# A mixed block on one core: one of eight expert products streams its input's high and low halves as one 512-column operand

**Profile.** One profiled execution on the slowest core, in us unless ns is written; L12 is line 12 of the kernel. 1 busy time (PEld: TensorE's weight loads), 2 busy tenths in 40 slices (PEclk: granted clock), 3 DMA queues, 4 the chain that ended last, 5 costly groups with the idle time before them and its releaser, 6 DMA issues.

```text
span 3286.1 us, 62941 instructions
## 1 busy us (share of the span) xinstructions
PE 3202.2 (97%) x22922; PEld 2863.6 (87%) x22922; DVE 1683.1 (51%) x3023; ACT 1487.9 (45%) x1984; POOL 2467.5 (75%) x1096
## 2 busy tenths in 40 slices
PE   8999889999999999998899999999999999999999
PEld 7888778988888888897789999998888888888888
DVE  3267546522222222587665958777712775158600
ACT  5465544544444454444454553443444334433433
POOL 6721255888888888875587887787898779887887
PEclk9999999999999999999999999999999999999999
DMA  6554203555555555652355555555555555555555
GB/s 225 186 161 134 72 16 132 191 190 190 187 190 189 175 185 189 198 169 90 104 187 172 181 184 167 167 180 173 172 192 185 173 172 186 188 182 170 172 195 167
DMA packets 158764, 553.25 MB, mean 168 GB/s; under 512 B 18000, under 2 KB 24288, under 8 KB 158496
## 3 DMA queue, kind: packets, MB, share of 16 engines
q1 hardware_dynamic: 152208, 541.37, 49.9%
q0 software_dynamic: 3248, 6.77, 0.9%
q10 hardware_dynamic: 3168, 3.15, 0.3%
HBM read 548.33 MB, written 2.88 MB: 168 GB/s over the span
## 4 chain that ended last, share of the span: by engine, by line
PE 78%; issue 7%; DVE 6%; POOL 6%; ACT 1%; DMA 1%; POOLq 0%; ACTq 0%; DVEq 0%; SPq 0%
PE ps L675 38%; PE ps L677 19%; PE ps L663 15%; POOL wl L569 6%; PE ps L894 2%; PE ps L1146 1%; DVE wl L1693 1%; DVE qhl L1675 1%; DVE from_u L2291 1%; DVE arena L1771 0%; ACT wh L1252 0%; DMA xT<-x 0%; PE ps L742 0%; DMA raw<-w_z 0%; POOL xT L650 0%
## 5 line engine op out<-in xcount | busy, mean ns | idle before, releaser
L569 POOL TENSOR_TENSOR wl<-raw,wh 128x1024 fp32r<-128x1024 f32 x980 | 2364.0, 2419 | 564.6 <-ACT wh L1252 563.0
L1252 ACT ACTIVATE wh<-raw 128x1024 fp32r<-128x1024 f32 (+1 forms) x1034 | 1085.6, 1053 | 1482.5 <-PE ps L677 1131.0
L675 PE MATMUL ps<-uhl,wh 128*128 128x512 f32 x2688 | 939.2, 396 | 12.3 <-DVE uhl L1675 11.1
L677 PE MATMUL ps<-uhl,wl 128*128 128x256 f32 x2688 | 747.6, 278 | 0.0
L663 PE MATMUL ps<-uhl,wh 128*128 128x256 f32 x4000 | 742.2, 288 | 5.3 <-POOL wl L569 2.1
L663 PEld LDWEIGHTS ps<-uhl,wh 128*128 128x128 f32 x4000 | 631.3, 194 | 14.0 <-issue 5.9
L675 PEld LDWEIGHTS ps<-uhl,wh 128*128 128x128 f32 x2688 | 504.8, 188 | 133.4 <-DVE wl L1693 11.4
L663 PE MATMUL ps<-uhl,wl 128*128 128x256 f32 x2000 | 569.1, 285 | 0.0
L675 PE MATMUL ps<-ehl,wh 128*128 128x512 f32 x1536 | 551.4, 400 | 0.0
L677 PEld LDWEIGHTS ps<-uhl,wl 128*128 128x128 f32 x2688 | 506.0, 188 | 0.1
L1684 DVE TENSOR_REDUCE ps<-ps 128x256 f32<-128x512 f32 x168 | 117.4, 699 | 637.3 <-PE ps L677 636.5
(11 more groups left out here) (350 smaller groups left out, 3607.9 us busy)
## 6 DMA issues: line engine op xcount, KB each, us to landing
raw<-w_u SPq DMA_DIRECT2D x256, 512.0 KB, 3.2
raw<-w_v SPq DMA_DIRECT2D x256, 512.0 KB, 3.2
raw<-w_gu SPq DMA_DIRECT2D x176, 512.0 KB, 4.3
raw<-w_down SPq DMA_DIRECT2D x80, 512.0 KB, 3.2
raw<-w_out SPq DMA_DIRECT2D x64, 512.0 KB, 3.2
raw<-w_z SPq DMA_DIRECT2D x54, 512.0 KB, 4.1
raw<-w_in SPq DMA_DIRECT2D x52, 512.0 KB, 3.2
raw<-w_qkv SPq DMA_DIRECT2D x48, 512.0 KB, 3.3
```

The lines of the kernel that those rows point to most:

```text
L569: pool.tensor_tensor(wl[:, slot, 0:width], raw[:, slot, 0:width], wh[:, slot, 0:width].bitcast(F32), ALU.subtract).then_inc(lo_ready, 1)
L675: pe.matmul(bank(b).rearrange("p (n t) -> p n t", n=2), wh[:, slot, at], both, start=first and c == 0, stop=False, skip_group_check=True)
L677: ins = pe.matmul(bank(b)[:, 0:T], wl[:, slot, at], high, start=False, stop=last and c == kt - 1, skip_group_check=True)
L1252: act.activation(wh[:, slot, 0:width], raw[:, slot, 0:width], ACT.Copy).then_inc(hi_ready, 1)
```

**Starting point.**

- median of 3 runs: 3287.42 us (3287.07 to 3293.27)
- the profiled execution: 3287.91 us, its span 3286.1 us
- TensorE busy: 3202.2 us, 97% of the span
- GpSimd busy: 2467.5 us, 75%
- VectorE busy: 1683.1 us, 51%
- ScalarE busy: 1487.9 us, 45%
- mean granted TensorE clock: 0.992

**Task.**

```python
def peer(xn, peer_w_q, peer_sub_keys, peer_u, peer_v):
    ...                                   # 8 heads pick 16 of 16384 experts for each token; gates = softmax(vals)
        u_sel = jnp.take(peer_u, ec, axis=0)
        h = jnp.einsum("cd,chkd->chk", xc, u_sel)
        a = jax.nn.gelu(h, approximate=False) * gc
        v_sel = jnp.take(peer_v, ec, axis=0)
        return jnp.einsum("chk,chkd->cd", a, v_sel)
```

**Modification.** u1 uses `pair_unit` as u2 and u3 do. Its tiles alternate between PSUM banks 0 and 1 as before, now with both halves of 256 columns. VectorE adds the halves of each tile into a new buffer `SUMS` in SBUF (two tiles of 256 columns at the end of the arena), in program order among the gate groups: after the second unit of a tile, ahead of the gate of the same place. gelu reads the sum from `SUMS`. TensorE may reuse a bank when its halves are added (`exp_sum`), no longer when gelu has read it. After the last gate group, the sums of tiles 28 to 31 take turns with the eight `expert_low` pieces, two behind each sum. The counts that later stages wait for shift accordingly; the rest is unchanged.

```diff
--- before.py
+++ after.py
@@ -423,6 +423,9 @@
 
         e_pair = EHL_PAIR + [last_pair]
 
+        SUMS = view(arena, E0 + E1, 2, T)
+        assert E0 + E1 + 2 * T <= ARENA
+
         def e_hi(q, j, n=1):
 
             if q < NQ - 1:
@@ -1168,16 +1171,18 @@
                 for j in range(4):
                     if first and q == 0 and j < 2:
                         pe.wait_ge(sub_ev, j + 1)
+                    elif first and q == 1 and j < 2:
+                        pe.wait_ge(u_ev, QJ + j - 1)
                     elif first and q >= 2 and j < 2:
                         pe.wait_ge(res_ready, (2 + q) * DT + j - 1)
                     else:
-                        pe.wait_ge(*((u_ev, i * (4 * span) + (QJ * q + 4 * k + j - 1)) if q < 2 else
-                                     (exp_sum, i * (4 * span) + (QJ * (q - 2) + 4 * k + j - 1))))
+                        pe.wait_ge(*((u_ev, i * (4 * span) + (4 * k + j - 1)) if q == 0 else
+                                     (exp_sum, i * (4 * span) + (QJ * (q - 1) + 4 * k + j - 1))))
                     for n in range(2):
                         g = BASE[f"u{q}"] + 8 * k + 2 * j + n
                         ready = i * (8 * span) + (g + 1)
-                        if q < 2:
-                            ins = unit(bank(4 * (1 - q) + j % 2)[:, 0:T], ready, g % RING,
+                        if q == 0:
+                            ins = unit(bank(4 + j % 2)[:, 0:T], ready, g % RING,
                                        lambda c: uh[:, UKT * n + c, :], lambda c: ul[:, UKT * n + c, :],
                                        first=n == 0, last=n == 1)
                         else:
@@ -1189,10 +1194,8 @@
             def experts_out(q, i, k=0, span=1, turn=None, first=False, last=False):
 
                 for d in range(2):
-                    if first and q == 0:
-                        pe.wait_ge(u_ev, QJ * 2 + d - 1)
-                    elif first and q < NQ - 1:
-                        pe.wait_ge(exp_sum, QJ * q + d - 1)
+                    if first and q < NQ - 1:
+                        pe.wait_ge(exp_sum, QJ * (q + 1) + d - 1)
                     else:
                         pe.wait_ge(res_ready, i * (2 * span) + ((3 + q) * DT + 2 * k + d - 1))
                     for s in range(V_U):
@@ -1595,7 +1598,7 @@
                         .then_inc(sub_ev, 1)
 
             def u_bank(q, j):
-                return 4 * (1 - q) + j % 2 if q < 2 else 4 + j
+                return 4 + (j if q else j % 2)
 
             def gelus(q, i, round_turn=None, rounds={}):
 
@@ -1605,11 +1608,13 @@
                         round_experts(round_turn, rounds[j])
                         round_experts(round_turn, rounds[j] + 1)
                     ahead(g, i, 8)
-                    if q < 2:
+                    if q == 0:
                         act.wait_ge(w_used, i * 8 + (g + 2))
                     else:
-                        act.wait_ge(exp_sum, i * 4 + (QJ * (q - 2) + j + 1))
-                    act.activation(HB[q][:, bass.ds(i * 4 + j, 1), :], ps[:, u_bank(q, j):u_bank(q, j) + 1, 0:T], ACT.Gelu)\
+                        act.wait_ge(exp_sum, i * 4 + (QJ * (q - 1) + j + 1))
+                    b = u_bank(q, j)
+                    act.activation(HB[q][:, bass.ds(i * 4 + j, 1), :],
+                                   SUMS[:, j % 2:j % 2 + 1, :] if q == 1 else ps[:, b:b + 1, 0:T], ACT.Gelu)\
                         .then_inc(u_ev, 1)
 
             def round_experts(q, k):
@@ -2300,17 +2305,30 @@
                         expert_low(lows_of, 2 * j)
                         expert_low(lows_of, 2 * j + 1)
 
+            def sum_and_gate(i, slots, k=0, span=1, groups=0, last=False):
+
+                for at in range(8 * span):
+                    if at % 2:
+                        j, n = at % 8 // 2, k + at // 8
+                        dve.wait_ge(w_used, i * (8 * span) + (BASE["u1"] + 8 * n + 2 * j + 2))
+                        dve.wait_ge(u_ev, i * (4 * span) + (QJ + 4 * n + j - 1))
+                        add_halves(SUMS[:, j % 2, :], j % 2).then_inc(exp_sum, 1)
+                    if at in slots:
+                        m = slots.index(at)
+                        gate(0, i, groups + m, PER, more=not last or m < len(slots) - 1)
+
             dve.wait_ge(u_ev, QJ)
             one_hots(0, 0, 0)
-            for m in range(len(FIRST_SLOTS)):
-                gate(0, 0, m)
+            sum_and_gate(0, FIRST_SLOTS)
             with dve.Fori(0, 2) as i:
-                for m in range(PER):
-                    gate(0, i, len(FIRST_SLOTS) + m, PER)
-            for m in range(len(LAST_SLOTS)):
-                gate(0, 2, len(FIRST_SLOTS) + m, PER, more=m < len(LAST_SLOTS) - 1)
-            for k in range(8):
-                expert_low(0, k)
+                sum_and_gate(i, PAIRED_SLOTS, 1, SPAN, len(FIRST_SLOTS))
+            sum_and_gate(2, LAST_SLOTS, 1, SPAN, len(FIRST_SLOTS), last=True)
+            for j in range(4):
+                dve.wait_ge(w_used, BASE["u1"] + 56 + 2 * j + 2)
+                dve.wait_ge(u_ev, QJ + 28 + j - 1)
+                add_halves(SUMS[:, j % 2, :], j % 2).then_inc(exp_sum, 1)
+                expert_low(0, 2 * j)
+                expert_low(0, 2 * j + 1)
 
             def add_out(q, i, d, k=0, span=1):
 
```

**Outcome.** New time over old: 1.0025, so close to no change.

| | before | after |
|---|---|---|
| median of 20 runs each | 3287.42 us | 3294.90 us (3287.79 to 3301.22) |
| ratio, with its 95% interval | | 1.0025 (1.0019 to 1.0031) |
| the profiled execution | 3287.91 us, span 3286.1 | 3294.14 us, span 3292.3 |
| mean granted TensorE clock | 0.992 | 0.990 |

What follows compares the result with a forecast made beforehand. The prediction took TensorE to bound the kernel; stream -4.4, start +2.4, later eights +1.0 and end +8.1 gave +7.1 us, 3295.0 against the profiled 3287.91, stated as 3294.5 us for the median, range 3289.0 to 3300.

Steps and rivals of the forecast that it cites:

- The end: End of u1: quarter 1's one-hots stand behind four sums and eight low pieces, so TensorE waits 8.1 us in v0.
- Rival 1: Low pieces behind tiles 28 to 31: VectorE keeps pace, the wait is 3.1 us, time 3289.5 us; chance 0.12.
- the sum: All predicted terms over the whole kernel together: +7.1 us.
- The stream: u1's matmuls in pair form: two units and a group take 6.03 us, saving 4.4 us, bounds 3.8 and 7.2.
- Rival 3: u1's matmuls save nothing, a weight tile still taking 0.36 us, while all waits stay: 3298.9 us; chance 0.04.
- The start: First eight units of u1: TensorE waits 0.9 and 1.5 us for one-hots behind sums, cost 2.4 us.
- The later eights: Later groups of eight units in u1: five tight places of 0.2 us each, together 1.0 us.
- Rival 2: VectorE becomes u1's bound because sums into SBUF take turns with splits: 22 us in all, 3317 us; chance 0.06.
- Rival 4: Faster: u3's pace throughout u1 and fewer waits, -3.2 us; beyond that only with a later stage changing pace; chance 0.03.

Runs made afterwards that it cites:

- Experiment 1: Changed kernel with quarter 1's first one-hots issued ahead of the last four sums and eight low pieces: 3285.04 us, ratio 0.9996 to the kernel before.
- Experiment 5: Changed kernel with u1's eight low pieces of 1024 columns made by four instructions of 2048: 3288.71 us, ratio 1.0007 to the kernel before.
- experiment 2: Changed kernel with the next group's one-hots issued ahead of the sum in u1's gate groups at odd places: 3291.39 us, ratio 1.0010 to the kernel before.
- experiment 3: On top of experiment 2, low pieces two tiles earlier and quarter 1's one-hots between the last two sums: 3283.98 us, ratio 0.9991 to the kernel before.
- experiment 4: Changed kernel with each of u1's eight low pieces of 1024 columns made by two instructions of 512: 3295.29 us in one run.

**Why the prediction was right.**

**The end** was sized right. The sequence of four sums and eight pieces took 25.4 us (25.3 predicted, from u2's start), the one-hots could be used 11.1 us after u1's end (10.9), and TensorE waited 8.24 us (8.1). Experiment 1 shows the cause: with the same pieces and another order the wait is gone. Rival 1, VectorE keeping pace, didn't happen: a pair took 4.93 to 6.16 us and not 2.6. Experiment 5 comes near to it, by longer pieces.

**Missing from the sum** is what the clock costs after the wait: 1.8 us in v0 by the gate groups, or 2.0 by the first matmuls of v0 and u2. The prediction said that from the wait on v0 runs as before, only later. That step the trace shows to be wrong. The Trainium skill, TensorE: Matmul & The Clock Gate, section HAM oscillation, tells of a kernel in which waiting let TensorE's clock fall to half; this trace agrees, with its 0.50.

**The stream** was over-sized for experiment 2, the kernel in which no gate waits: 3.1 us where 4.4 was taken, and under the lower bound of 3.8. Two units and a group take 194.5 / 32 = 6.08 us there, and not v0's 6.03. The starts of TensorE's matmuls show where the difference lies. Away from the gate groups (448 of 512 steps in each case) a weight tile follows the one before after 0.360 us in u1 before, 0.354 in u1 of experiment 2, and 0.351 both in v0 before and in the changed kernel's own u1. So in the changed kernel the stream gained more, 4.2 us, near the 4.4: u1 came out 1.6 shorter with 2.6 of waits in it (the stretches around its gate groups add up to 38.7 us, in experiment 2 to 36.1). Why the pace is not the same was not tried; it is taken up in the last section. The rule for the gap that the prediction takes from the Trainium skill, TensorE: Matmul & The Clock Gate, section Back-to-back issue gap, gives an estimate of 1.3 us saved; neither the 3.1 nor the 4.2 agrees with it. Rival 3, no saving at all, is excluded by experiments 2 and 3.

**The start** came as forecast, with smaller waits: 0.6 and 1.2 us where 0.9 and 1.5 stood, after the same units. **The later eights:** besides these two, u1 shows six waits of the weight loads with 1.6 us together. All waits of u1 come to the 2.6 us above, where 2.4 + 1.0 = 3.4 were taken. Removing them gains only 1.5 us in u1 (experiment 2), since its pace is then the slower one.

**Rival 2**, VectorE as u1's bound, is excluded: a sum into SBUF takes 0.69 us beside splits, and VectorE still waits for TensorE in 15 of u1's 32 sums, 25.2 us in all. **Rival 4** fails, since u2 and u3 only changed places in pace in the two traces.

So the mechanism was right, and that the sum came within 0.4 us of the medians is in part luck. Two errors have opposite signs: stream and waits of u1 came out at -1.6 instead of -1.0, the end at 10.2 instead of 8.1. In the two profiles that makes 8.6, where the sum had 7.1; the medians have 7.5 and the ratio 8.2, and these differences are less than the scatter of the stretch ahead of u1.

**What to carry to other kernels.**

When work is put into the order of an engine that has free time, look not at the engine's load but at what stands behind the new waits and who waits for that: here 25 us of work, begun 17 us before u1's end, stood ahead of one small instruction that TensorE needed 3 us after it. Issue first what the bound engine needs next, and the rest behind it: moving one call won the 8 us back. A wait of the bound engine can cost more than its length, so look at the granted clock behind it.

**What the runs showed of the hardware.**

- The granted clock fell to 0.50 in waits of 8.2 us (the changed kernel) and 12.1 us (halves), and fell too in the wait of 3.8 us (2048 columns). In and after the wait of 1.7 us in experiment 1 it stayed 1.00. At 0.50 a weight tile took 0.64 us instead of 0.35. It came back while TensorE was working, after a further 2.0 us had been lost in the changed kernel and 2.7 with the 2048 columns.
- u2 and u3 each run at one of two paces, 177.8 or 180.5 us from their first to the next stage's first matmul, and no edit here touches them: before has 180.5 and 177.8, after 177.8 and 180.5, experiments 1 and 4 twice 177.8. This 2.7 us is as large as the gain that was sought. The two paces show in single units, from the first matmul of one to the next's: 2.77 or 2.83 us, at a granted clock of 1.00. In u2 of both kernels the first eleven units take 2.77, the two behind them are longer (2.95 and 2.92 before, 2.94 and 2.88 after), and from there on units take 2.83 before and 2.77 after. What decides it stays open.
